# Keys and values turned by summing products, earlier probabilities and a compact result

**Trace summary.** One profiled execution on the slowest core, in us unless ns is written; L12 is line 12 of the kernel. 1 busy time (PEld: TensorE's weight loads), 2 busy tenths in 40 slices (PEclk: granted clock), 3 DMA queues, 4 the chain that ended last, 5 costly groups with the idle time before them and its releaser, 6 DMA issues.

```text
span 811.9 us, 9301 instructions; the slowest of 8 cores (804.4 to 811.9 us)
## 1 busy us (share of the span) xinstructions
PE 745.2 (92%) x3562; PEld 467.8 (58%) x3562; DVE 652.3 (80%) x733; ACT 561.3 (69%) x697; POOL 6.2 (1%) x15
## 2 busy tenths in 40 slices
PE   3959999999998998999899999999999999999992
PEld 2536666669665788866556666555555544554451
DVE  6748989988878887997997888878887777887783
ACT  5566767877677867886777777777776666766661
POOL 0000000000000000000000000000000000000000
PEclk9988999999999999999989999999999999999997
DMA  8999999999999997999999999999999999999964
GB/s 269 329 341 332 343 331 339 335 317 337 327 339 343 340 303 258 328 342 343 344 328 339 347 342 333 338 345 340 340 339 344 343 333 337 340 338 339 336 234 27
DMA packets 42092, 261.91 MB, mean 323 GB/s; under 512 B 6385, under 2 KB 11121, under 8 KB 11328
## 3 DMA queue, kind: packets, MB, share of 16 engines
q1 hardware_dynamic: 41472, 258.38, 95.1%
q0 software_dynamic: 576, 2.94, 1.1%
HBM read 260.08 MB, written 1.22 MB: 322 GB/s over the span
## 4 chain that ended last, share of the span: by engine, by line
PE 51%; DMA 31%; DVE 10%; ACT 5%; issue 2%; SPq 0%; DVEq 0%; ACTq 0%
PE main L1092 45%; DMA raw<-weights 29%; DVE low L748 5%; ACT high L708 3%; DMA raw<-own 2%; PE scores L1246 1%; PE side L1121 1%; PE scores L1213 1%; PE scores L1011 1%; PE main L1011 1%; DVE folded_rest L748 1%; DVE squares_summed L770 1%; DVE mem_mixed L882 1%; DVE queries_by_key_low L921 1%; ACT mem_turned_high L595 0%
## 5 line engine op out<-in xcount | busy, mean ns | idle before, releaser
L748 DVE TENSOR_TENSOR low<-raw,high 128x1024 fp32r<-128x1024 f32 x384 | 447.9, 1221 | 95.8 <-ACT high L708 94.8
L708 ACT ACTIVATE high<-raw 128x1024 fp32r<-128x1024 f32 x384 | 382.0, 1053 | 116.7 <-DMA raw<-weights 95.8
L1092 PE MATMUL main<-high,tokens 128*68 128x512 f32 x896 | 245.8, 396 | 3.1 <-issue 3.1
L1092 PEld LDWEIGHTS main<-high,tokens 128*68 128x68 f32 x896 | 122.6, 139 | 84.2 <-issue 4.6
L1092 PE MATMUL main<-high,hidden 128*68 128x512 f32 x512 | 140.4, 396 | 4.3 <-ACT high L708 4.0
L748 DVE TENSOR_TENSOR more_low<-more_raw,high 128x1024 fp32r<-128x1024 f32 x96 | 112.7, 1221 | 17.0 <-ACT high L708 16.8
L708 ACT ACTIVATE high<-more_raw 128x1024 fp32r<-128x1024 f32 x96 | 95.9, 1052 | 31.6 <-DMA more_raw<-weights 27.7
L1092 PE MATMUL main<-low,tokens 128*68 128x512 f32 x344 | 108.2, 395 | 1.1 <-DVE low L748 0.8
L1092 PEld LDWEIGHTS main<-high,hidden 128*68 128x68 f32 x512 | 68.0, 138 | 58.6 <-ACT high L708 11.0
L1092 PEld LDWEIGHTS main<-low,tokens 128*68 128x68 f32 x344 | 46.6, 138 | 36.0 <-DVE low L748 6.6
L1092 PE MATMUL main<-low,hidden 128*68 128x512 f32 x168 | 54.1, 403 | 2.2
(11 more groups left out here) (157 smaller groups left out, 562.3 us busy)
## 6 DMA issues: line engine op xcount, KB each, us to landing
raw<-weights SPq DMA_DIRECT2D x134, 1024.0 KB, 27.2
raw<-own SPq DMA_DIRECT2D x54, 1024.0 KB, 16.7
more_raw<-weights SPq DMA_DIRECT2D x42, 1024.0 KB, 32.1
more_raw<-own SPq DMA_DIRECT2D x6, 1024.0 KB, 16.7
raw<-own SPq DMA_DIRECT2D x8, 512.0 KB, 12.3
mem_rows<-mem SPq DMA_DIRECT2D x1, 2048.0 KB, 33.4
cached_keys<-cache_k SPq DMA_DIRECT2D x1, 2048.0 KB, 24.8
cached_values<-cache_v POOLq DMA_DIRECT2D x1, 2048.0 KB, 15.5
```

The lines of the kernel that those rows point to most:

```text
L708: act.activation(high_of(n)[:, cols], raw(n)[:, cols], ACT.Copy).then_inc(high_ready, 1)
L748: return dve.tensor_tensor(ins_out, whole, high.bitcast(F32), ALU.subtract)
L1092: ins = pe.matmul(main_bank(b, c)[0:rows, 0:cols], tokens, w[:, kk, cols * c:cols * c + cols], start=start and x == 0, stop=stop and x == ...
```

**Old kernel.**

| what | us |
|---|---|
| time, median of 3 | 820.45 (820.14 to 874.18) |
| the profiled execution, time | 813.72 |
| its span on the slowest core (core 6) | 811.9 |
| spans of the eight cores | 804.4 to 811.9 |
| TensorE busy | 745.2 (92%) |
| VectorE busy | 652.3 (80%) |
| ScalarE busy | 561.3 (69%) |
| HBM read | 260.08 MB, 322 GB/s over the span |

**Computes.**

```python
def _mem_kv(mem, g_mem, w_k, w_v):
    m = _rms(mem, g_mem)
    k = (m @ w_k).reshape(Bn, N_MEM, N_XHEADS, XHEAD_DIM)
    v = (m @ w_v).reshape(Bn, N_MEM, N_XHEADS, XHEAD_DIM)
    return k, v

def _cross_attn(h, k, v, w_q, w_o):
    q = (h @ w_q).reshape(Bn, L, N_XHEADS, XHEAD_DIM)
    s = jnp.einsum('blhd,bmhd->bhlm', q, k) / math.sqrt(XHEAD_DIM)
    p = jax.nn.softmax(s, axis=-1)
    o = jnp.einsum('bhlm,bmhd->blhd', p, v).reshape(Bn, L, D_MODEL)
    return o @ w_o

def _layer(x, mem_k, mem_v, ...):
    h = _rms(x, norm_mix)
    proj = h @ w_in                      # [u | B | C | v]
    ...                                  # pooling and conv mixers: ya, yb
    x = x + jnp.concatenate([ya, yb], axis=-1) @ w_out
    x = x + _cross_attn(_rms(x, norm_attn), mem_k, mem_v, w_q, w_o)
    hm = _rms(x, norm_mlp) @ w_up
    x = x + jnp.square(jax.nn.relu(hm)) @ w_down
    return x                             # y = _rms(x, norm_final)
```

**Modification.** Rows of keys (k) and values (v): instead of a transpose with the identity, TensorE multiplies by a 128 x 64 matrix (two identities below each other), which turns the product and sums its two halves. All of a k block then stands in one PSUM bank (the banks take turns), and VectorE does one subtraction in place of a subtraction and an addition. The probabilities of the groups 0 to 2 are scaled with another lag; folds of the first two k blocks, and the copies ahead of them, move by a weight unit; the table load after the exponentials moves to after the sample's outputs. In the last weight unit TensorE finishes the first column half before the second. The final norm writes to a compact buffer, and two DMA queues (SyncE's and ScalarE's) store two pieces each.

```diff
...
     "mem": 0, "w_pool": 1, "cache_k": 4, "extra_0": 0, "extra_1": 8, "fold": 2,
     "pool_diff": 1, "pool_map": 3, "conv": 0, "gate": 1, "turn_mem": 3, "sample_scores": 2,
-    "fold_k": 1, "turn_sample": 3, "scores": 3, "softmax": 0, "probs": 1,
+    "fold_k": 1, "turn_sample": 5, "scores": 3, "softmax": 0, "probs": 0,
     "turn_probs_0": 4, "turn_probs_1": 4, "mem_mix": 1, "fold_v": 1, "sample_out": 1, "sample_turn": 2}
-ACT_LAG = {"conv": 4, "fold_out": 1, "fold_q": 1}
-DVE_LAG = {"conv": 4, "fold_out": 1, "fold_q": 1, "probs": 1, "pool_diff": 3}
+COPY_LAG = {("q", 1): 1, ("k", 0): 1, ("k", 1): 1}
+ACT_LAG = {"conv": 4, "fold_out": 1, "fold_q": 1, "fold_first_k": 1, "softmax_1": 1}
+DVE_LAG = {"conv": 4, "fold_out": 1, "fold_q": 1, "fold_first_k": 1, "softmax_1": 1, "probs_1": 1, "pool_diff": 3}
 OTHER_LOADS = {FIRST["mix", 1] + LAG["mem"]: "mem", FIRST["mix", 1] + LAG["w_pool"]: "w_pool", FIRST["q", 0] + LAG["cache_k"]: "cache_k"}
...
 FOLDED = [b for b in BLOCKS if b[0] != "mix"]
-PAIRED = [b for b in FOLDED if b[0] != "v"]
+PAIRED = [b for b in FOLDED if b[0] not in ("k", "v")]
+def fold_bank(block):
+    return block[1] % 2 if block[0] == "k" else 0
 MIX, ATTN, MLP, FINAL = range(4)
...
 def kind(what, *args):
+    if what == "fold" and args[0] in (("k", 0), ("k", 1)):
+        return "fold_first_k"
+    if what in ("softmax", "probs") and args[0] == 1:
+        return f"{what}_1"
     return f"fold_{args[0][0]}" if what == "fold" else what
...
         elif what == "fold":
             block = args[0]
-            add(0, what, block, 0)
+            add(fold_bank(block), what, block, 0)
             if block in PAIRED:
                 add(1, what, block, 1)
...
         XS = at("tokens", [P, KT, 2, T], F32R, xs_at)
         MAIN_OUT = new("main_out", [P, 2, 512])
-        FOLDED_REST = new("folded_rest", [P, CH, OWN])
+        PAIR_SUM = new("pair_sum", [P, OWN])
         MEM_COLS = [new(f"mem_{n}", [P, MT]) for n in ("squares", "var", "root", "root_t", "rstd")]
         TABLE_OUT = new("table_out", [P, 1])
...
         QKH, QKL = (at(f"queries_by_key_{n}", [P, KT, 2, OWN], F32R, offset) for n, offset in (("high", xs_at), ("low", mem_at + 2 * MT * D * 4)))
         HS = at("hidden", [P, FT, 2, T], F32R, mem_at)
+        RESULT = at("result", [P, KT, T], F32, mem_at)
         assert FT * 2 * T <= 2 * MT * D + 2 * KT * OWN
...
         sample_high, sample_split = sem("sample_high"), sem("sample_split")
         x_added, kv_copied = sem("x_added"), sem("kv_copied")
+        pair_sum_made = sem("pair_sum_made")
         slice_high, slice_split, values_kept = sem("slice_high"), sem("slice_split"), sem("values_kept")
         rows_stored, kv_stored, y_stored = sem("rows_stored"), sem("kv_stored"), sem("y_stored")
-        var_ready, root_ready = sem("var_ready"), sem("root_ready")
+        var_ready, root_ready, first_summed = sem("var_ready"), sem("root_ready"), sem("first_summed")
         dve_steps = sem("dve_steps")
...
             return bank[:, 0:n * t].rearrange("p (j t) -> p j t", t=t)
-        def folded(n, split):
-            return F[:, 0:n // PK, :].rearrange("p c (j a t) -> p (c j) a t", a=2, t=OWN)[:, 0:n, split, :]
+        def folded(block, n):
+            return F[:, fold_bank(block), 0:n * OWN].rearrange("p (j t) -> p j t", t=OWN)
         def main_bank(block, c):
...
             return PAR[:, at_:at_ + n].unsqueeze(2).broadcast_to([P, n, t])
+        def store_result(eng, p):
+            eng.wait_ge(normal, PIECES * FINAL + p + 1)
+            eng.dma_start(y_t[:, piece(p), :], RESULT[:, piece(p), :]).then_inc(y_stored, 16)
         with nc.Block() as block:
...
                         for e, row in enumerate(OWN_ROWS[n]):
                             sp.dma_start(to[:, e, :, :], own[row].rearrange("p (k n) -> p k n", n=HD)[:, :, cols]).then_inc(raw_loaded[slot], 16)
-                for p in range(PIECES):
-                    sp.wait_ge(normal, PIECES * FINAL + p + 1)
-                    sp.dma_start(y_t[:, piece(p), :], XG[:, piece(p), 0:T]).then_inc(y_stored, 16)
+                for p in range(0, PIECES, 2):
+                    store_result(sp, p)
                 sp.wait_ge(y_stored, 16 * PIECES)
...
                     stage, i = b
-                    act.wait_ge(units_used, LAST[b] + 1)
+                    if LAST[b] == SPLITS - 1:
+                        act.wait_ge(first_summed, 1)
+                    else:
+                        act.wait_ge(units_used, LAST[b] + 1)
                     if stage == "mix":
                         out, rows = {0: (U, TH), 1: (CG, TZ), 3: (BG, T)}[i]
...
                     cols = geometry(b)[2]
                     for c in range(COPIES[b]):
+                        if c:
+                            act.wait_ge(units_used, LAST[b] + 1)
                         act.activation(MAIN_OUT[0:rows, c, 0:cols], main_bank(b, c)[0:rows, 0:cols], ACT.Copy).then_inc(copied, 1)
...
                         act.activation(PROBS[:, g % PROB_SLOTS, :], SCORES[g], ACT.Exp, bias=NEG_MAX[:, g:g + 1], scale=SCALE,
                                        accum_out=ROW_SUM[:, g:g + 1]).then_inc(exps, 1)
-                        if g == GROUPS - 1:
-                            load_table(ACT.Abs_reciprocal_sqrt)
                     elif what == "norm":
                         norm, = args
...
                         act.wait_ge(sample_turned, 1)
                         act.activation(sample_tokens(0), SAMPLE_TURNED, ACT.Copy).then_inc(sample_high, 1)
+                        load_table(ACT.Abs_reciprocal_sqrt)
                     elif what == "turn_probs":
                         g, = args
...
                         elif stage == "k":
                             head, half = key_block(b)
-                            for c in range(2):
-                                wait_filled(act, "fold", args[0], c)
+                            wait_filled(act, "fold", args[0], 0)
                             if head >= 2:
                                 act.wait_ge(scored, half + 1)
-                            act.activation(QKH[:, CH * half:CH * half + CH, head % 2, :], folded(CH, 0), ACT.Copy).then_inc(qk_high, 1)
+                            act.activation(QKH[:, CH * half:CH * half + CH, head % 2, :], folded(args[0], CH), ACT.Copy).then_inc(qk_high, 1)
                         elif stage == "v":
                             wait_filled(act, "fold", args[0], 0)
-                            act.activation(XS[:, piece(b), 0, 0:OWN], folded(PK, 0), ACT.Copy).then_inc(o_high, 1)
+                            act.activation(XS[:, piece(b), 0, 0:OWN], folded(args[0], PK), ACT.Copy).then_inc(o_high, 1)
                         elif stage == "up":
                             for c in range(2):
...
                         cut(n)
                     for b in BLOCKS:
-                        if LAST[b] + AHEAD == n and COPIES[b]:
+                        if LAST[b] + COPY_LAG.get(b, AHEAD) == n and COPIES[b]:
                             copy_out(b)
                     for what in ACT_SHARES[n]:
                         part(*what)
+                for p in range(1, PIECES, 2):
+                    store_result(act, p)
             @block.vector
...
                         if norm == MIX and p and (p % (PIECES // EARLY_CUTS)) == 0:
                             cut(p // (PIECES // EARLY_CUTS) - 1)
-                        dve.tensor_tensor(XG[:, piece(p), 0:t], XG[:, piece(p), 0:t],
+                        out = RESULT if norm == FINAL else XG
+                        dve.tensor_tensor(out[:, piece(p), 0:t], XG[:, piece(p), 0:t],
                                           RSTD[:, 0:t].unsqueeze(1).broadcast_to([P, PK, t]), ALU.mult).then_inc(normal, 1)
                         if p and norm != FINAL:
...
                             head, half = key_block(b)
                             ks = slice(CH * half, CH * half + CH)
-                            if b:
-                                dve.wait_ge(qk_split, b)
-                            else:
+                            if not b:
                                 dve.wait_ge(kv_stored, 32)
                                 dve.wait_ge(values_kept, 1)
                             dve.wait_ge(qk_high, b + 1)
-                            steps.then(low(FOLDED_REST[:, :, :], folded(CH, 0), QKH[:, ks, head % 2, :]))
-                            dve.tensor_tensor(QKL[:, ks, head % 2, :], FOLDED_REST[:, :, :], folded(CH, 1), ALU.add).then_inc(qk_split, 1)
+                            low(QKL[:, ks, head % 2, :], folded(args[0], CH), QKH[:, ks, head % 2, :]).then_inc(qk_split, 1)
                         elif stage == "v":
                             dve.wait_ge(o_high, b + 1)
-                            skip = SLICED if b == 0 else 0
-                            ks = slice(PK * b + skip, PK * b + PK)
```

(45 more changed lines are left out.)

**Predicted.** The prediction took the transfers to bound the kernel. It summed 2.5 us from the attention-stage gap and 5.5 us from the end to 8 us, so 820.45 becomes 812.5 us, range 806 to 819.

**Outcome.** New time over old: 0.9899, so faster.

The changed kernel takes 811.07 us (median of 8 runs, 809.68 to 813.12) where the kernel before took 819.79 us (median of 8, beside it). The ratio is 0.9899, with a 95% interval of 0.9885 to 0.9913: faster by 8.3 us, 7.1 to 9.4. One of the eight runs of the kernel before, at 874.18 us, was in a slower state of the chip, and the ratios of this document leave such runs out. The same kernel measured again on another occasion, where the kernel before took 827.03 us, came out at a ratio of 0.9947 (0.992 to 0.9973), 4.4 us, and the two intervals do not meet. So the size of the gain differs between occasions by more than its interval. The profiled executions were nearer to each other, 810.21 against 813.72 us, because the profiled one of before was faster than any of that kernel's timed runs beside it.

A forecast was written before the change was run, and what follows sets the result against it.

The forecast's parts named there:

- 5.5 us on the end: Behind the last weight: faster landing 4.4 us, second queue about 0.5, column halves about 0.6, all on the path.
- The transfers bound the kernel, so a saving counts where they had stopped, above all behind the last weight: Whole kernel: transfers run at 343 GB/s and engines keep up; savings count only at an attention-stage gap and behind the last weight.
- A quarter of the packets lands a piece in 3.5 us instead of 7.9, saving 4.4 us: Final store: a compact result has a quarter of the packets, four times as long, so pieces land sooner, saving 4.4 us.
- The second queue takes 0.5 us off: Final store: a second queue takes two issues off the first, saving about 0.5 us.
- The last unit in column halves takes 0.6 us off: Last weight unit: finishing in column halves lets the first copy run under matmuls, saving about 0.6 us.
- 2.5 of the 5.3 us of the pause in the attention stages come back: Gap at 300 to 320 us: it loses 5.3 us; fewer VectorE passes and reordered probabilities and copies recover 2.5 us.
- the new folds, the products that turn and sum, keep the pace of the transposes: Attention stages: as many folds remain, 64 columns wide instead of 128, with their pace expected to stay near what it was.
- the new order (other lags for probabilities, early folds and copies, and a later table load) wins back some waits: Attention stages: reordered probabilities and copies take some of the 4.4 us that TensorE waited before the folds.
- The risk named, that copies one unit earlier make ScalarE wait and the gap grow to 17 us, for 828 us in all: Stages k and v: ScalarE waits for TensorE, roundings come late, gap grows from 5 us; the store gains little; 828 us.

**Why the prediction was right, and which terms were wrong.**

**The main cause.** The kernel became 8.3 us faster (ratio 0.9899, 0.9885 to 0.9913) because of its end, and there mainly because its result is stored in long packets. With the whole end changed and the attention stages untouched, the kernel before had ratios of 0.9908, 0.9939 and 0.9902 on three occasions, 7.5 us on the first. With the compact result alone, on the old single queue, it went to 0.9943 (0.9924 to 0.9962), 4.7 us, and the mean time from the first store's issue to the last instruction from 9.2 us to 3.7. The change to the attention stages gave nothing and probably cost about 3 us.

**The forecast of 812.5 us (range 806 to 819, gain 8 us)** came true at 811.07 us, but not because its sum was right. It put 5.5 us on the end and 2.5 us on the attention stages. Measured apart on one chip, the end gave 7.5 us and the attention part took 3.4, which would make 4.1. On another occasion the changed kernel did gain only 4.4 us (ratio 0.9947, 0.992 to 0.9973). That the first measurement was so near to 8 is in part luck, and why it is larger than the sum of its parts was not found.

- *The transfers bound the kernel, so a saving counts where they had stopped, above all behind the last weight: right.* The gain is behind the last weight, where nothing else runs. In the profile before, 2112 packets of under 512 B moved at 44 to 73 GB/s for most of the store; 576 packets, most of them over 512 B, move the same 0.56 MB at 313 to 391 (with the one queue kept it was less even, 210 to 368 on one core).
- *A quarter of the packets lands a piece in 3.5 us instead of 7.9, saving 4.4 us: right in kind, too small.* A piece lands after 1.8 us. First issue to last instruction fell by 5.8 us in the mean of the cores and from 11.4 to 3.4 us, 8.0, on the slowest core of each profile. The step mis-sized was the landing time of a compact piece, 3.5 us for a measured 1.8. The spread over the cores (6.8 to 11.4 us) went with it. For the slowest core this is worth about what the mean says: in the profile before, the core that issued its store last did so at 802.6 us, so with 3.4 us on every core the last one would have ended at 806.0 instead of 811.9, an estimate of 5.9 us.
- *The second queue takes 0.5 us off: too large.* Between one queue and two the same stretch went from 3.7 to 3.5 us, 0.2 us, as a mean over eight cores.
- *The last unit in column halves takes 0.6 us off: about that, as far as single executions show it.* The first copy starts at 798.03 us, 1.3 us before TensorE's last matmul ends. From the issue of the last weight load to the first store the mean of the cores went from 43.0 to 42.5 us, where single cores differ by 2 us. It was not tried alone.
- *2.5 of the 5.3 us of the pause in the attention stages come back: wrong.* Two steps failed. The first is that the new folds, the products that turn and sum, keep the pace of the transposes. They keep it for one instruction and double the instructions: 18.5 us of TensorE instead of 10.0, on an engine that is busy all through the pause, against 5.5 us that VectorE saves. With these products alone, in the old order, the kernel's time did not move (ratio 0.9992, 0.9976 to 1.0008): the two come out even. The second is that the new order (other lags for probabilities, early folds and copies, and a later table load) wins back some waits. With this order on top of the products the ratio was 1.0041 (1.001 to 1.0072), 0.5% slower on the same chip. The chain of waits from 255 to 350 us shows the exchange (start, us on the chain, engine, tile, line, instructions). The transposes on it before, on core 6:

```profile
269.73 1.06 PE side L1112 x8
...
293.81 0.87 PE side L1112 x8
...
304.93 0.66 PE side L1112 x7
...
346.07 0.44 PE side L1112 x4
```

and after, in the same stretch of the changed kernel's slowest core, the turning products that lie on the chain:

```profile
256.35 1.73 PE side L1144 x16
...
270.42 3.65 PE side L1144 x16
...
282.59 1.73 PE side L1144 x16
...
300.12 1.73 PE side L1144 x16
...
312.03 1.73 PE side L1144 x16
...
319.35 1.73 PE side L1144 x16
...
328.52 0.45 PE side L1144 x4
...
341.97 0.84 PE side L1144 x8
```

Eight pieces of a block take 0.87 us as transposes and 1.73 us as summing products, and 3.0 us of them on the chain have become 13.6. Sixteen of them took 3.65 us at 270.42 us because the granted clock was low there (0.67 from 270 to 280 us), so 1.9 us of the 13.6 is the clock. VectorE's two passes of a key block stood on the same chain before, six times, as here (core 6):

```profile
280.09 0.70 DVE folded_rest L748
280.81 0.69 DVE queries_by_key_low L921
...
287.78 0.70 DVE folded_rest L748
288.51 0.69 DVE queries_by_key_low L921
```

After, none of them does. But a time on the chain is not a saving: the chain now runs through TensorE where it ran through VectorE. Of each pair the change takes away the first pass only, 4.1 us of the some 8 that the six pairs had there. Of the 13.6 us, the second pass of each product is about 5.8 (an estimate: half of each entry at full clock). The kernel with the products alone has even more of them on its chain, 14.9 us in this stretch, and was as fast as the kernel before. So the chain shows where the work went, and the runs show what it was worth.
- *The risk named, that copies one unit earlier make ScalarE wait and the gap grow to 17 us, for 828 us in all: came in part, in another place, and for less.* The pause did grow: as a mean of eight cores from 250 to 350 us the transfers ran at 314 GB/s before and 299 after, which is 1.46 MB, or 4.3 us at 343 GB/s. The waits do not name those copies: ScalarE waited for TensorE's main products 0.6 us in that stretch on the slowest core, and at most 1.0 on any. They name the turned key products (us in total, times, longest), before, with the products alone, and after, on the slowest core of each:

```profile
ACT queries_by_key_high L683 <- PE side L1112: 1.5, 2, 0.9
```

```profile
ACT queries_by_key_high L695 <- PE side L1119: 3.5, 5, 1.3
```

```profile
ACT queries_by_key_high L702 <- PE side L1144: 7.9, 6, 4.2
```

Over the eight cores this wait was 1.4 to 2.3 us before, 3.5 to 3.7 with the products alone, and 4.8 to 7.9 in the changed kernel; with the new order and one pass for each product it was 1.8 to 4.2. It is long where the new order and the second pass meet, as the pause is; that it is the cause is argued and not shown.

The transfers in this window, a mean of eight cores each: 304 to 314 GB/s in five executions with untouched attention stages, 308 with the products alone, 295 to 299 in three executions with products of two passes in the new order, and 312 in one with one pass in the new order.

**What stays open.** The new order was not tried without the summing products, nor its parts (probabilities, folds and copies of the first two key blocks, table load) one by one, so which of them costs the 0.5% is not known. With one pass for each turning product, in the new order, the ratio was 0.991 (0.9887 to 0.9934) where the end alone had 0.9939 beside it; this hints that the new order does no harm once the products are short, but the intervals overlap and the changed kernel was not run there. Executions with untouched attention stages differ among themselves by 10 GB/s in the window, so single executions settle little. And the ratio of the changed kernel, 0.9899 on one occasion and 0.9947 on another, is not explained.

**What to carry to other kernels.**

A store that ends the kernel is on the path in full: look at its packet sizes first, and write the last result to a buffer whose rows are contiguous, before thinking of queues. A change that takes a pass from one engine and gives the work to another is to be priced in instructions of the new form, not by the width of its operands, and on the engine that is busy where the transfers pause. When a total comes out right, measure its terms apart, and the whole again on another occasion: here the end gave 2 us more than forecast, the attention part took 3 us where 2.5 were to be gained, and the repeat had half the gain.

**What was not expected of the hardware.**

- A product of float32 operands, 128 x 128 by 128 x 64, takes two TensorE instructions (156 records in the execution for 78 turning products), and eight of them 1.73 us; a transpose of float32 takes one, eight of them 0.87 us. Half the columns made a pass no shorter (0.11 us for each instruction in both). In the rounded type the same product is one instruction (78 records), and eight of them 0.81 us.
- The strided store ran at about 200 GB/s for 1.2 us and then at 44 to 73, and its length from first issue to end was 6.8 to 11.4 us depending on the core; in the execution of the attention part alone (strided store) 8.2 to 8.6 us on four cores and 11.5 to 12.1 on the others. The compact one was 3.3 to 3.8 us on every core in every execution.
- Dividing the store over two queues changed the stretch from first issue to end by 0.2 us (3.7 to 3.5), once its packets were long.
